# The second layer's modulation computed in the even attention instead of in the routing

## The chip, the cores and the metric

One core of one Trainium2 chip runs the whole two-layer trunk. The metric is the device time in microseconds of one execution, the median of several.

## The reference

Each layer makes six modulation vectors for the latent and for the context stream from the same conditioning vectors, with weights of its own. They depend on nothing that the layers compute, so the second layer's can be made at any time before the second layer starts.

```python
for l in range(DEPTH):                       # DEPTH = 2, D_MODEL = 1024
    mod_lat = jax.nn.silu(c) @ ada_w[l] + ada_b[l]          # ada_w[l]: 1024 x 6144
    mod_ctx = jax.nn.silu(c_ctx) @ ada_w[l] + ada_b[l]
    sh1, sc1, g1, sh2, sc2, g2 = jnp.split(mod_lat[:, None, :], 6, axis=-1)
    ...
    h_lat = rms_norm(x_lat, norm1_g[l]) * (1.0 + sc1) + sh1
    ...                                      # l = 0: attention and gated mixer; l = 1: neighbourhood attention and convolution
    x_lat = x_lat + g1 * (m_lat @ w_out)
    h2_lat = rms_norm(x_lat, norm2_g[l]) * (1.0 + sc2) + sh2
    f_lat = moe_ffn(h2_lat, router_w, router_b, moe_w_gate[l], moe_w_up[l], moe_w_down[l])
    x_lat = x_lat + g2 * f_lat
```

## The kernel before

The stages follow one another with a barrier between them: the first layer's modulation, its projections, the even attention, the routing, the experts, and then the second layer. The even attention goes through ten windows, one for each tile of 128 tokens (a latent tile has 20 steps of scores and values, a context tile 4), and in each window the output product, the norm and the router of the tile before and the queries and maxima of the next are laid between the steps, at places on a scale of 20. All engines follow this one order of events, each in its own queue. The output product and the router share the bank ps_g. The routing is a long chain of small VectorE operations; beside it the second layer's modulation is computed from 24 loads of 1 MB, through ten buffers and three banks, and its result is stored before the barrier. The loads of the first two experts' weights are issued in the routing too, some ahead of and some behind the modulation's.

Of the kernel before, what the change touches and what calls it, by code (L numbers as in the profile page):

```python
# [27 lines left out]
ALU = mybir.AluOpType  # L28
# [97 lines left out]
class ModulationPart:  # L126
# [58 lines left out]

    def finish(self, eng):
        eng.wait_ge(self.stored, 16 * 4 * len(self.sets))


def modulation(nc, k, c, c_ctx, ada_w, ada_b, weights):  # L190
# [1004 lines left out]
class EvenPlan:  # L1195
# [3 lines left out]
    def __init__(self):  # L1199
        self.tiles = [0, 1, 2, LT, 3, 4, 5, LT + 1, 6, 7]  # L1200
        self.steps, self.first, self.last = [], {}, {}
        for i, tile in enumerate(self.tiles):
            for g in range(2):
                self.first[i, g] = len(self.steps)
                self.steps += [(i, g, kt) for kt in self.key_tiles(i)]
                self.last[i, g] = len(self.steps) - 1
        self.events, self.banks, self.drains = [], {}, {}
        self.next_bank, self.uses = 0, [0, 0, 0]
        nt = len(self.tiles)
        for what in self.prepare(0):  # L1210
            self.event(*what)
        for u in range(2):
            self.event('scores', u)
        for i in range(nt):
            a, b = self.first[i, 0], self.last[i, 1] + 1
            side = self.side_work(i)
            for u in range(a, b):
                for what in [x for at, x in side if self.step_of(at, x, b - a) == u - a]:
                    self.event(*what)
                if u + 2 < len(self.steps):  # L1220
                    self.event('scores', u + 2)
                self.event('values', u)
                if u in (self.last[i, 0], self.last[i, 1]):
                    self.event('drain', i, self.steps[u][1])
        for _, what in self.finish(nt - 1):
            self.event(*what)
# [28 lines left out]
    def side_work(self, i):  # L1255
        out = list(self.finish(i - 1)) if i else []
        if i + 1 < len(self.tiles):
            ready = self.prepare(i + 1)
            n = len(ready) - 4
            out += [(0, ready[0]), (0, ready[1])] + [(1 + 16 * j // n, x) for j, x in enumerate(ready[2:-2])]  # L1260
            out += [(18, ready[-2]), (18, ready[-1])]
        return sorted(out, key=lambda x: x[0])

    def event(self, what, *a):
        if what in ('q', 'max', 'shift', 'mixed', 'h'):
# [81 lines left out]
        eng.wait_ge(self.copied, 16 * 96)  # L1347


def attend_even(nc, k, w_out, bias_rows):  # L1350


    plan = EvenPlan()
# [2 lines left out]
    with Phase(nc, "at0") as ph:  # L1356
# [19 lines left out]
        rw_hi, rw_lo = ph.sb("rw_hi", [P, KD, NE], F32R), ph.sb("rw_lo", [P, KD, NE], F32R)  # L1376
        lT = ph.sb("lT", [NE, P])
        bias_rows.place(ph, k)
        ps_s = [ph.ps(f"ps_s{i}", [P, 512]) for i in range(3)]
        ps_t = [ph.ps(f"ps_t{i}", [P, 4, P]) for i in range(3)]  # L1380
        ps_o = ph.ps("ps_o", [P, 512])
# [25 lines left out]
        with nc.Block() as block:  # L1407

            @block.sync
            def _(sp):  # L1410
# [10 lines left out]
                for v in range(2):  # L1421
                    for dst, what in ((gate, G1), (scale2, SC2), (shift2, SH2)):
                        sp.dma_start(dst[:, v, :], k.mod_d[0, v, what * D:(what + 1) * D].partition_broadcast(P)
                                     ).then_inc(S["rows_in"], 16)
                sp.dma_start(rw[:, :, :], k.router_w.rearrange("(c p) e -> p c e", p=P)).then_inc(S["rw_in"], 16)
                for n, (c, half) in enumerate(w.pieces):
                    if n >= w.RAW:
                        sp.wait_ge(w.lo_done, n - w.RAW + 1)
                    dst, src = w.raw[n % w.RAW], w_rows(c)
                    if c < 4:  # L1430
                        for s in range(2):
                            sp.dma_start(dst[s * HD:(s + 1) * HD, :], src[s][:, half * 512:(half + 1) * 512]).then_inc(w.raw_in[n % w.RAW], 16)
                    else:
                        sp.dma_start(dst[:, :], src[:, half * 512:(half + 1) * 512]).then_inc(w.raw_in[n % w.RAW], 16)
                for i in range(nt):
                    t = tiles[i]
                    if i == 0:
                        sp.wait_ge(w.lo_done, len(w.pieces))
                    else:
                        sp.wait_ge(S["x_stored"], 16 * i)  # L1440
                        sp.wait_ge(S["n_scaled"], i)
                        filled(sp, 'mixed', i - 1)
                    sp.dma_start(m[:, :], k.m_d[t * P:(t + 1) * P, :]).then_inc(S["m_in"], 16)
                    sp.dma_start(x[:, :], k.stream_in(t)).then_inc(S["x_in"], 16)
                    if i == 0:
                        load_q(2)
                    if i + 3 < nt:
                        load_q(i + 3)
                    sp.wait_ge(S["x_added"], 2 * (i + 1))
                    sp.dma_start(k.x_d[t * P:(t + 1) * P, :], x[:, :]).then_inc(S["x_stored"], 16)  # L1450
                    sp.wait_ge(S["h_ready"], i + 1)
                    sp.dma_start(k.h_d[t * P:(t + 1) * P, :], h[:, :]).then_inc(S["h_stored"], 16)
                sp.wait_ge(S["x_stored"], 16 * nt)
                sp.wait_ge(S["h_stored"], 16 * nt)

            @block.scalar
            def _(act):
# [98 lines left out]
            def _(dve):  # L1556
# [6 lines left out]
                                                ).then_inc(w.lo_done, 1)  # L1563

                nc.vector.memset(as_f32(k_one[HD:P, :, :]), 1.0).then_inc(S["copied"], 1)
                dve.wait_ge(S["nmx_zero"], 1)
                for ev in plan.events:
                    what, i = ev[0], ev[1]
                    if what == 'values' and i == 1:
                        dve.wait_ge(S["rows_in"], 16 * 7)  # L1570
                        for v in range(2):
                            nc.vector.scalar_tensor_tensor(scale2[:, v, :], scale2[:, v, :], 1.0, gain[:, :], ALU.add, ALU.mult
                                                           ).then_inc(S["rows_ready"], 1)
                        dve.wait_ge(S["rows_ready"], 2)
                        dve.wait_ge(S["rw_hi_done"], 1)
                        nc.vector.tensor_tensor(rw_lo[:, :, :], rw[:, :, :], as_f32(rw_hi[:, :, :]), ALU.subtract).then_inc(S["rw_ready"], 1)
# [75 lines left out]
            def _(pe):  # L1652
# [12 lines left out]
                pe.wait_ge(S["ones_ready"], 1)  # L1665
                for ev in plan.events:
                    what, i = ev[0], ev[1]
                    if what == 'q':
                        g = ev[2]
                        pe.wait_ge(S["q_in"], 16 * (i + 1))  # L1670
                        ps, full = bank(*ev)
# [49 lines left out]
                    elif what == 'out':  # L1721
# [6 lines left out]
                            pe.wait_ge(S["tmp_ready"], 2 * i + half)  # L1728
                        if i and not half:
                            pe.wait_ge(S["router_done"], i)  # L1730
                        cols = slice(half * 512, (half + 1) * 512)
                        split_product(ps_g[:, :], aT_hi, aT_lo, w.hi, w.lo, cols).then_inc(S["g_full"], 1)
                    elif what == 'h':
# [6 lines left out]
                    elif what == 'router':  # L1740
                        if i == 0:
                            pe.wait_ge(S["rw_ready"], 1)
                        for half in range(2):
                            emptied(pe, 'h', i, half)
                        pe.wait_ge(S["tmp_ready"], 2 * (i + 1))
                        split_product(ps_g[0:NE, 0:P], rw_hi, rw_lo, hT_hi, hT_lo, slice(0, P)).then_inc(S["router_full"], 1)
                    elif what == 'logits':
                        pe.wait_ge(S["router_copied"], i + 1)
# [551 lines left out]
def moe(nc, k, keep, l, t, nt):  # L2300
# [8 lines left out]
        k.gates = keep.enter_context(nc.sbuf_tensor("gates", [P, max_blocks(nt) + 1], I32))  # L2309
    with Phase(nc, f"mw{l}") as ph:  # L2310
        raw = RawWeights(ph, t['moe_w_gate'][l], t['moe_w_up'][l], t['moe_w_down'][l])
        route(nc, k, l, nt, raw, t['k_lower'], t['k_count'], t['k_token'], t['k_lane'], t['k_block'], t['ada_w'], t['ada_b'])
        experts(nc, k, l, raw, nt)


# [16 lines left out]
                     ).then_inc(self.d_in, 16)  # L2332


def route(nc, k, l, nt, raw, lower, count, token, lane_row, block_row, ada_w, ada_b):


    with Phase(nc, f"ro{l}") as ph:
# [33 lines left out]
        chain_p, upto_ready = ph.sem("chain_p"), ph.sem("upto_ready")  # L2372
        lists_in, lanes_ready, blocks_ready, slots_full = ph.sem("lists_in"), ph.sem("lanes_ready"), ph.sem("blocks_ready"), ph.sem("slots_full")
        ones_ready = ph.sem("ones_ready")
        part = ModulationPart(ph, k, 1, ada_w, ada_b, 10) if l == 0 else None
        with nc.Block() as block:

            @block.sync
            def _(sp):
# [5 lines left out]
                sp.dma_start(block_no[:, :], block_row[0:most].partition_broadcast(P)).then_inc(lists_in, 16)  # L2385

                raw.load_gu(sp, 0, 0)
                if part:
                    part.load(sp)
                raw.load_d(sp, 0)  # L2390
                raw.load_gu(sp, 1, 1)
                if part:
                    for s in range(len(part.sets)):
                        part.store(sp, s)
                    part.finish(sp)
                sp.wait_ge(consts_in, 64)

            @block.scalar
            def _(act):
                nc.scalar.activation(aff[:, :, :], k.logits[:, 0:nt, :], ACT.Sigmoid).then_inc(aff_done, 1)  # L2400
                if part:
                    part.load_bias(act)

            @block.vector
            def _(dve):
# [84 lines left out]
                if l == 0:  # L2490
                    step(ts(in_block[:, 0, 0:most], ps_slots[:, 0:most], float(NO_ROW - SEQ), 0.0, ALU.add, ALU.is_ge))
                    step(ts(k.gates[:, :], in_block[:, 0, 0:most], 6.0, float(G2), ALU.mult, ALU.add))
                if part:
                    for s in range(len(part.sets)):
                        part.add_bias(dve, s)

            @block.tensor
            def _(pe):
# [12 lines left out]
                        n = j * nt + i  # L2511
                        mm = nc.tensor.matmul(ps_slots[:, :], in_lane[:, n, :], in_block[:, n, :], start=(n == 0), stop=(n == 2 * nt - 1))
                mm.then_inc(slots_full, 1)
                if part:
                    for s in range(len(part.sets)):
                        part.product(pe, s)

            @block.gpsimd
            def _(pool):
# [380 lines left out]
def build(nc, t, out, stop=None):  # L2900
# [27 lines left out]
    with ExitStack() as ctx:  # L2928
# [16 lines left out]
        with ExitStack() as keep:  # L2945
# [8 lines left out]
                             t['b_bs'][0], t['k_rope'])  # L2954
            if stop == 'pe':
                return k
            attend_even(nc, k, t['ev_w_out'][0], BiasRows((t['c_rpb'][0], t['k_rpb_back'][0]), t['k_skew']))
        if stop == 'at0':
            return k
        with ExitStack() as keep:  # L2960
# [37 lines left out]
```

## Time and profile before

| what | before |
|---|---|
| median of 3 runs (lowest to highest) | 2842.38 us (2842.27 to 2843.78) |
| the profiled execution, its span | 2841.47 us, 2839.4 us |
| busy: TensorE, VectorE, ScalarE, GpSimd | 84%, 53%, 34%, 26% |
| read and written in HBM | 423.45 MB, 101.81 MB |
| first and last gated output product of the attention (VectorE, L1621) | 467.2 us, 901.4 us |
| last operation of the attention, first of the routing (VectorE) | 916.10 us, 921.14 us |
| first operation of the experts | 1013.12 us |

The span is the time from the first to the last instruction in the profile of one execution. Rows give a start or a stretch in us from the start of that span, then busy time. A matmul in f32 shows as two records.

### The profile page before, as it was taken

How to read it: one execution, taken by the hardware profiler on the slowest of the kernel's cores; microseconds unless marked ns; L12 is line 12 of the kernel's file. 1: busy time of each engine (PE TensorE's matmuls, PEld its weight loads, DVE VectorE, ACT ScalarE, POOL GpSimd, SP SyncE). 2: the span in 40 equal slices, each digit the busy share in tenths (PEclk: the TensorE clock that was granted, in tenths of full speed). 3: DMA queues.
4: the chain of work that ended last, by engine and by line, in shares of the span. 5: the costliest groups of instructions: out<-in, count | busy, mean ns of one | idle time of the engine just before them, and what ended most of it. 6: DMA issues, size and time to landing. Idle time of an engine off the chain costs nothing. (4 is left out here: it accounts for less than half of the span.)

```text
span 2839.4 us, 31675 instructions
## 1 busy us (share of the span) xinstructions
PE 2382.1 (84%) x10611; PEld 1765.4 (62%) x10612; DVE 1509.5 (53%) x2070; ACT 955.2 (34%) x1254; POOL 746.7 (26%) x719
## 2 busy tenths in 40 slices
PE   5399979989896559999996596994998875999997
PEld 0178845556564148888885474773665654888775
DVE  2245554344342345765563447984775226676774
ACT  1122234333332034544451331112553113454642
POOL 0233313541111013433332124220321431222221
PEclk9999979999898679999998798997999986999998
DMA  9311143454331968878773544344773326778882
GB/s 384 129 38 57 42 130 123 135 160 130 97 85 45 413 235 289 272 262 298 252 226 98 179 149 123 100 119 129 207 183 90 109 80 241 272 252 309 303 287 58
DMA packets 302926, 503.15 MB, mean 177 GB/s; under 512 B 113643, under 2 KB 158433, under 8 KB 296672
## 3 DMA queue, kind: packets, MB, share of 16 engines
q1 hardware_dynamic: 177744, 381.91, 38.8%
q0 software_dynamic: 26176, 81.38, 10.2%
q10 hardware_dynamic: 98896, 38.45, 5.3%
q8 instruction: 62, 1.02, 0.2%
q14 instruction: 48, 0.39, 0.0%
HBM read 423.45 MB, written 101.81 MB: 185 GB/s over the span
## 5 line engine op out<-in xcount | busy, mean ns | idle before, releaser
L2738 DVE TENSOR_TENSOR ex_gu_lo<-mw_gu,ex_gu_hi 128x2048 fp32r<-128x2048 f32 x128 | 287.3, 2287 | 89.6 <-ACT ex_gu_hi L2684 86.6
L2684 ACT ACTIVATE ex_gu_hi<-mw_gu 128x2048 fp32r<-128x2048 f32 x128 | 237.6, 1910 | 133.2 <-PEq L102 125.6
L1711 PE MATMUL at_ps_o<-at_pT,at_v_one 128*128 128x512 f32 x336 | 176.8, 607 | 9.8 <-ACT at_total L1492 9.4
L2820 PE MATMUL ex_ps_g<-ex_gu_hi,ex_xT_hi 128*128 128x512 f32 x408 | 170.0, 417 | 14.5 <-DVE ex_xT_lo L2738 9.7
L2820 PE MATMUL ex_ps_y<-ex_d_hi,ex_hT_hi 128*128 128x512 f32 x408 | 166.4, 408 | 8.6 <-DVE ex_d_lo L2738 7.2
L1480 ACT ACTIVATE at_pT<-at_ps_s 128x512 f32<-128x512 f32 x168 | 99.5, 594 | 209.8 <-PE at_ps_s L1704 209.5
L2820 PE MATMUL ex_ps_g<-ex_gu_hi,ex_xT_lo 128*128 128x512 f32 x408 | 164.8, 404 | 0.0
L2820 PE MATMUL ex_ps_g<-ex_gu_lo,ex_xT_hi 128*128 128x512 f32 x408 | 164.8, 404 | 0.0
L2820 PE MATMUL ex_ps_y<-ex_d_hi,ex_hT_lo 128*128 128x512 f32 x408 | 162.2, 398 | 0.0
L2820 PE MATMUL ex_ps_y<-ex_d_lo,ex_hT_hi 128*128 128x512 f32 x408 | 162.0, 397 | 0.0
L2820 PE MATMUL ex_ps_u<-ex_gu_hi,ex_xT_lo 128*128 128x512 f32 x408 | 161.1, 395 | 0.0
L2820 PE MATMUL ex_ps_u<-ex_gu_hi,ex_xT_hi 128*128 128x512 f32 x408 | 161.1, 395 | 0.0
L2820 PE MATMUL ex_ps_u<-ex_gu_lo,ex_xT_hi 128*128 128x512 f32 x408 | 161.1, 395 | 0.0
L2738 DVE TENSOR_TENSOR ex_d_lo<-mw_d,ex_d_hi 128x2048 fp32r<-128x2048 f32 x64 | 143.7, 2286 | 26.9 <-ACT ex_d_hi L2684 26.9
L1058 DVE SCALAR_TENSOR_TENSOR po_acc<-cv_yT,cv_taps,po_acc 128x512 f32<-128x512 f32 (+1 forms) x120 | 146.3, 1282 | 0.0
L1592 DVE TENSOR_REDUCE at_mx<-at_ps_t 128x1 f32<-128x512 f32 (+1 forms) x168 | 108.5, 677 | 25.9 <-PE at_ps_t L1683 25.1
L2766 DVE SCALAR_TENSOR_TENSOR ex_y<-ex_ps_y,ex_share,ex_gate 128x512 f32<-128x512 f32 x102 | 73.4, 746 | 91.9 <-PE ex_ps_y L2820 53.6
L2684 ACT ACTIVATE ex_d_hi<-mw_d 128x2048 fp32r<-128x2048 f32 x64 | 118.8, 1908 | 6.8 <-DMA mw_d<-in_moe_w_down 6.8
L1683 PE MATMUL at_ps_t<-k_both,at_q_both 128*128 128x512 f32 (+1 forms) x208 | 103.1, 560 | 18.9 <-DVE at_mx L1592 8.9
L2091 PE MATMUL at_ps_o<-at_pT,at_vo 128*128 128x512 f32 (+3 forms) x256 | 114.0, 526 | 1.5 <-ACT at_pT L1914 1.2
L2684 ACT ACTIVATE ex_xT_hi<-ex_ps_x 128x512 fp32r<-128x512 f32 x106 | 57.8, 596 | 164.1 <-PE ex_ps_x L2814 164.0
L2778 DVE TENSOR_TENSOR ex_sg<-ex_sg,ex_ps_u 128x512 f32<-128x512 f32 x51 | 34.8, 682 | 135.5 <-PE ex_ps_u L2820 135.5
(497 smaller groups left out, 5793.1 us busy)
## 6 DMA issues: line engine op xcount, KB each, us to landing
mw_gu<-in_moe_w_gate SPq DMA_DIRECT2D x32, 2048.0 KB, 11.4
mw_gu<-in_moe_w_up SPq DMA_DIRECT2D x32, 2048.0 KB, 20.0
mw_d<-in_moe_w_down SPq DMA_DIRECT2D x32, 2048.0 KB, 10.6
mod_mod_w<-in_ada_w SPq DMA_DIRECT2D x24, 1024.0 KB, 10.9
ro_mod_w<-in_ada_w SPq DMA_DIRECT2D x24, 1024.0 KB, 19.4
edge_d<-rows_d ACTq DMA_DIRECT2D x64, 160.0 KB, 2.8
cw_w_hi<-hT_d SPq DMA_DIRECT2D x20, 512.0 KB, 5.4
at_skew<-in_k_skew POOLq DMA_DIRECT2D x32, 240.0 KB, 4.8
```

The costliest lines, as they stand in the source:

```text
L1058: ins = nc.vector.scalar_tensor_tensor(dst, src, o.taps[:, c, t:t + 1], dst, ALU.mult, ALU.add)
L1480: nc.scalar.activation(pT[u % 3][:, :], ps_s[u % 3][:, :], ACT.Exp).then_inc(S["exp_done"], 1)
L1592: nc.vector.tensor_reduce(mx[:, heads[0]:heads[-1] + 1, c], src.rearrange("p (h t) -> p h t", t=size), AX.X, ALU.max).then_inc(read, 1)
L1683: mm = nc.tensor.matmul(flat[:, n * size:(n + 1) * size], q_both[i % 2][g][:, j * P:(j + 1) * P], k.k0_both[:, g, a:a + size], start=True, ...
L1711: nc.tensor.matmul(ps_o[:, :], v_one[:, kt, g:g + 2, :].rearrange("p a d -> p (a d)"), pT[u % 3][:, :], start=(u == plan.first[i, g]), sto ...
L2091: nc.tensor.matmul(ps_o[g][:, c0 * P:c1 * P], vo[h % 2][:, kt, :, :].rearrange("p a d -> p (a d)"), pT[s % 3][:, 0:n], start=(s == plan.fi ...
L2684: nc.scalar.activation(dst, src, ACT.Copy).then_inc(sem, 1)
L2738: sub = lambda dst, a, b, sem: nc.vector.tensor_tensor(dst, a, as_f32(b), ALU.subtract).then_inc(sem, 1)
L2766: nc.vector.scalar_tensor_tensor(y[:, c], ps_y[i][:, :], share[:, 0:1], gate2[:, c], ALU.mult, ALU.mult).then_inc(y_read[i], 1)
L2778: nc.vector.tensor_tensor(h[:, :], sg[:, :], ps_u[:, :], ALU.mult).then_inc(S["h_ready"], 1)
L2820: mm = nc.tensor.matmul(out, a[:, c, :], b[:, c, cols], start=(c == 0 and j == 0), stop=(c == chunks - 1 and j == 2))
```

## The change

The class ModulationUnits computes the second layer's modulation in 32 units (four sets of 1536 columns, eight units of 128 rows each). A unit is one load of 128x1536 (768 KB) into the one buffer mod_w, four products of 384 columns into four groups of two partitions of ps_g, and one VectorE addition of 128x384 to the running sum mod_row, which begins with the bias. Four units go in each latent window, at places 1, 4, 11 and 14 (in the first window 9, 12, 15 and 18), each addition one place later. All loads go through SyncE's queue between the attention's own. The routing no longer has any of it.

```diff
+class ModulationUnits:
+    C = 384
+    SETS = 4
+    UNITS = SETS * KD
+    def __init__(self, ph, k, l, ada_w, ada_b):
+        self.w = ph.sb("mod_w", [P, 4 * self.C])
+        self.row = ph.sb("mod_row", [P, self.C])
...
+    def group(self, n):
+        return slice(32 * n, 32 * n + 2)
+    def clear(self, dve, bank):
+        self.nc.vector.memset(self.row[:, :], 0.0).then_inc(self.cleared, 1)
+        self.nc.vector.memset(bank[:, 0:self.C], 0.0).then_inc(self.cleared, 1)
+    def load(self, sp, u):
+        s, i = divmod(u, KD)
+        if u:
+            sp.wait_ge(self.used, u)
+        sp.dma_start(self.w[:, :], self.ada_w[self.l, i * P:(i + 1) * P, s * 4 * self.C:(s + 1) * 4 * self.C]).then_inc(self.w_in, 16)
+    def load_bias(self, sp, s):
+        sp.wait_ge(self.cleared, 2)
+        if s:
+            sp.wait_ge(self.stored, 64 * s)
+        for n in range(4):
+            a = (4 * s + n) * self.C
+            sp.dma_start(self.row[self.group(n), :], self.ada_b[self.l, a:a + self.C].partition_broadcast(2)).then_inc(self.b_in, 16)
+    def store(self, sp, s):
+        sp.wait_ge(self.added, KD * (s + 1))
...
+            sp.dma_start(self.k.mod_d[self.l, :, a:a + self.C], self.row[self.group(n), :]).then_inc(self.stored, 16)
+    def product(self, pe, u, bank):
+        pe.wait_ge(self.w_in, 16 * (u + 1))
+        if u:
+            pe.wait_ge(self.added, u)
+        else:
+            pe.wait_ge(self.cleared, 2)
+        for n in range(4):
+            mm = self.nc.tensor.matmul(bank[self.group(n), 0:self.C], self.k.sT[:, u % KD, :], self.w[:, n * self.C:(n + 1) * self.C],
+                                       start=True, stop=True)
+        mm.then_inc(self.used, 1)
+    def add(self, dve, u, bank):
+        dve.wait_ge(self.used, u + 1)
+        if u % KD == 0:
+            dve.wait_ge(self.b_in, 64 * (u // KD + 1))
+        else:
+            dve.wait_ge(self.added, u)
+        self.nc.vector.tensor_tensor(self.row[:, :], bank[:, 0:self.C], self.row[:, :], ALU.add).then_inc(self.added, 1)
@@ class EvenPlan
+        self.windows = [i for i, tile in enumerate(self.tiles) if tile < LT]
...
+        if i in self.windows:
+            for j, at in enumerate((1, 4, 11, 14) if i else (9, 12, 15, 18)):
+                out += [(at, ('mod', i, j)), (at + 1, ('mod_add', i, j))]
...
+    def unit(self, i, j):
+        return 4 * sum(1 for n in self.windows if n < i) + (j if i in self.windows else 0)
@@ def attend_even, sync
+                part.load(sp, 0)
+                part.load_bias(sp, 0)
                 for n, (c, half) in enumerate(w.pieces):
...
+                    if n in (10, 13):
+                        part.load(sp, (n - 10) // 3 + 1)
                 for i in range(nt):
                     if i == 0:
                         sp.wait_ge(w.lo_done, len(w.pieces))
+                        part.load(sp, 3)
+                        part.load(sp, 4)
...
                         load_q(i + 3)
+                    u = plan.unit(i + 1, 0)
+                    own = i + 1 in plan.windows
+                    if own:
+                        part.load(sp, u + 1)
+                        part.load(sp, u + 2)
                     sp.wait_ge(S["x_added"], 2 * (i + 1))
                     sp.dma_start(k.x_d[t * P:(t + 1) * P, :], x[:, :]).then_inc(S["x_stored"], 16)
+                    if own:
+                        part.load(sp, u + 3)
                     sp.wait_ge(S["h_ready"], i + 1)
                     sp.dma_start(k.h_d[t * P:(t + 1) * P, :], h[:, :]).then_inc(S["h_stored"], 16)
+                    if own:
+                        if u + 4 < part.UNITS:
+                            part.load(sp, u + 4)
+                        if (u + 4) % KD == 0:
+                            part.store(sp, u // KD)
+                            if u + 4 < part.UNITS:
+                                part.load_bias(sp, u // KD + 1)
...
+                sp.wait_ge(part.stored, 64 * part.SETS)
@@ vector
+                part.clear(dve, ps_g)
...
+                    if what == 'mod_add':
+                        part.add(dve, plan.unit(i, ev[2]), ps_g)
@@ tensor
+                    if what == 'mod':
+                        if ev[2] == 0 and i >= 2:
+                            pe.wait_ge(S["router_done"], i - 1)
+                        if ev[2] == 2 and i:
+                            pe.wait_ge(S["tmp_ready"], 2 * i)
+                        part.product(pe, plan.unit(i, ev[2]), ps_g)
...
+                        if not half:
+                            pe.wait_ge(part.added, plan.unit(i + 1, 2))
                         split_product(ps_g[:, :], aT_hi, aT_lo, w.hi, w.lo, cols)
...
+                        pe.wait_ge(part.added, plan.unit(i + 1, 4))
                         split_product(ps_g[0:NE, 0:P], rw_hi, rw_lo, hT_hi, hT_lo, slice(0, P))
@@ def route
-        part = ModulationPart(ph, k, 1, ada_w, ada_b, 10) if l == 0 else None
...
                 raw.load_gu(sp, 0, 0)
-                if part:
-                    part.load(sp)
                 raw.load_d(sp, 0)
                 raw.load_gu(sp, 1, 1)
-                if part:
-                    for s in range(len(part.sets)):
-                        part.store(sp, s)
-                    part.finish(sp)
...
-                if part:
-                    part.load_bias(act)
...
-                if part:
-                    for s in range(len(part.sets)):
-                        part.add_bias(dve, s)
...
-                if part:
-                    for s in range(len(part.sets)):
-                        part.product(pe, s)
```

## Rows read from the trace of the kernel before

**Rows 1.** Busy time by stretch: us; busy of each engine; clock, DMA share, GB/s.

```profile
600.00:680.00 80.00, 74.99 (x304) 49.95 (x303) 33.59 (x55) 27.96 (x50) 33.31 (x37) 1.00 0.56 148
...
975.00:1013.00 38.00, 15.09 (x76) 0.96 (x72) 5.50 (x8) 0.00 (x0) 0.00 (x0) 0.59 0.94 376
```

**Rows 2.** Timeline of the routing's end: start and duration in us, engine, operation.

```profile
954.36 0.18 DVE L2492 TENSOR_SCALAR gates<-ro_in_block 128x37 int32<-128x37 f32 x1
...
981.09 1.04 PE L168 MATMUL ro_mod_acc<-ro_mod_w,sT 128*2 128x512 f32 x8 [0.94 <-DMA ro_mod_w<-in_ada_w]
...
983.88 1.89 PE L168 MATMUL ro_mod_acc<-ro_mod_w,sT 128*2 128x512 f32 x8 [1.75 <-DMA ro_mod_w<-in_ada_w]
...
1013.12 0.52 POOL L2655 MEMSET ex_y<- 128x512 f32 x1 [79.97 <-POOLq L102]
```

**Rows 3.** DMA issues from 900 to 1030 us: count, size, median us to landing.

```profile
ro_mod_w<-in_ada_w SPq DMA_DIRECT2D x24, 1024.0 KB, 19.4
...
x_d<-at_x SPq DMA_DIRECT2D x1, 512.0 KB, 2.6
```

More of the change, by code:

```diff
@@ L187, in finish @@
         eng.wait_ge(self.stored, 16 * 4 * len(self.sets))
+class ModulationUnits:
[3 more added lines that the diff above has]
+    def __init__(self, ph, k, l, ada_w, ada_b):
+        self.nc, self.k, self.l, self.ada_w, self.ada_b = ph.nc, k, l, ada_w, ada_b
+        self.w = ph.sb("mod_w", [P, 4 * self.C])
+        self.row = ph.sb("mod_row", [P, self.C])
+        self.w_in, self.used, self.added = ph.sem("mod_w_in"), ph.sem("mod_used"), ph.sem("mod_added")
+        self.b_in, self.stored, self.cleared = ph.sem("mod_b_in"), ph.sem("mod_stored"), ph.sem("mod_cleared")
+    def group(self, n):
[18 more added lines that the diff above has]
+        for n in range(4):
+            a = (4 * s + n) * self.C
+            sp.dma_start(self.k.mod_d[self.l, :, a:a + self.C], self.row[self.group(n), :]).then_inc(self.stored, 16)
[5 more added lines that the diff above has]
+            pe.wait_ge(self.cleared, 2)
+        for n in range(4):
+            mm = self.nc.tensor.matmul(bank[self.group(n), 0:self.C], self.k.sT[:, u % KD, :], self.w[:, n * self.C:(n + 1) * self.C],
[8 more added lines that the diff above has]
+        self.nc.vector.tensor_tensor(self.row[:, :], bank[:, 0:self.C], self.row[:, :], ALU.add).then_inc(self.added, 1)
@@ L1347, in finish, with attend_even @@
         eng.wait_ge(self.copied, 16 * 96)
-def attend_even(nc, k, w_out, bias_rows):
+def attend_even(nc, k, w_out, bias_rows, ada_w, ada_b):
     plan = EvenPlan()
@@ L1378, in attend_even @@
         bias_rows.place(ph, k)
+        part = ModulationUnits(ph, k, 1, ada_w, ada_b)
         ps_s = [ph.ps(f"ps_s{i}", [P, 512]) for i in range(3)]
@@ L1667, in _ @@
                     what, i = ev[0], ev[1]
-                    if what == 'q':
+                    if what == 'mod':
[4 more added lines that the diff above has]
+                        part.product(pe, plan.unit(i, ev[2]), ps_g)
+                    elif what == 'q':
                         g = ev[2]
@@ L2311, in moe @@
         raw = RawWeights(ph, t['moe_w_gate'][l], t['moe_w_up'][l], t['moe_w_down'][l])
-        route(nc, k, l, nt, raw, t['k_lower'], t['k_count'], t['k_token'], t['k_lane'], t['k_block'], t['ada_w'], t['ada_b'])
+        route(nc, k, l, nt, raw, t['k_lower'], t['k_count'], t['k_token'], t['k_lane'], t['k_block'])
         experts(nc, k, l, raw, nt)
@@ L2332, in load_d, with route @@
                      ).then_inc(self.d_in, 16)
-def route(nc, k, l, nt, raw, lower, count, token, lane_row, block_row, ada_w, ada_b):
+def route(nc, k, l, nt, raw, lower, count, token, lane_row, block_row):
     with Phase(nc, f"ro{l}") as ph:
@@ L2956, in build @@
                 return k
-            attend_even(nc, k, t['ev_w_out'][0], BiasRows((t['c_rpb'][0], t['k_rpb_back'][0]), t['k_skew']))
+            attend_even(nc, k, t['ev_w_out'][0], BiasRows((t['c_rpb'][0], t['k_rpb_back'][0]), t['k_skew']),
+                        t['ada_w'], t['ada_b'])
         if stop == 'at0':
```

## The prediction

> Where the work goes now, the even attention, TensorE sets the pace: it is busy for 75.0 of 80 us at the full granted clock, VectorE for 33.6 [rows 1]. Where the work comes from, the routing, TensorE is idle most of the time and the DMA engines are full (share 0.94) [rows 1]: there the stage waits for 24 MB of modulation weights.
>
> Removed: the routing's own chain on VectorE ends at 954.36 + 0.18 = 954.5 us, yet the experts start at 1013.1 us [rows 2]. Only modulation stands between: its units, its sums, its twelve small stores. Without it the three weight loads of the experts (10 MB, at the 376 GB/s of rows 1 about 27 us from 920) land before 950, so the barrier can fall about 1 us after the chain: 57 us are taken off the path.
>
> Added: 32 units on a TensorE that is nearly full. A unit of 4 x 512 columns took 1.04 us warm, 1.89 us at the low clock [rows 2]. With 384 columns that is about 0.8 us, and with the change from full-array products and back I take 0.9 to 1.0: 32 of them cost about 30 us. VectorE has room for the 32 sums. The single buffer adds waits: a store of 512 KB lands in 2.6 us [rows 3], so a load of 768 KB should land in about 4 us, while units stand two or three steps apart at about 3 us each. Most loads are hidden; a few are not, where an x store or a q load stands ahead in the queue. In the first window the loads of m, x and the next q come only after the fourth unit, which should make TensorE wait once by 3 to 5 us. I take 6 us for all waits.
>
> Sum: 2842 - 57 + 30 + 6 = 2821.
>
> The strongest way to no gain or a loss: loads land as late as in the full routing (19.4 us [rows 3]) or as units interrupt the products the clock falls, so that a unit costs 1.9 us; 32 x 1.9 = 61 us and the waits then give 2852.
>
> Predicted 2820 us, range 2806 to 2836; faster by over 0.2% 0.88, within 0.2% 0.06, slower 0.06.

## The result, and the profile after

The change made the kernel faster, by far less than forecast.

| what | before | after |
|---|---|---|
| median of 20 runs (lowest to highest) | 2840.61 us (2835.41 to 2844.57) | 2833.86 us (2826.86 to 2841.81) |
| ratio, 95% interval | | 0.9977 [0.997, 0.9985] |
| span of the profiled execution | 2839.4 us | 2827.3 us |
| last logits of the attention | 916.1 us | 965.8 us |
| first operation of the experts | 1013.1 us | 1004.9 us |
| from there to the end | 1826.3 us | 1822.4 us |

In the two traces the attention ends 49.7 us later, and from its last logits to the experts it takes 39.1 us instead of 97.0, 57.9 less. That leaves 8.2 us. The other 3.9 us between the two spans lie behind the experts' start, where the kernels are alike; single executions spread more than that, and the medians are 6.8 us apart.

The routing's end after, as in [rows 2]: the chain's last operation, and the experts, which start 1.0 us after its end.

```profile
1003.69 0.18 DVE L2594 TENSOR_SCALAR gates<-ro_in_block 128x37 int32<-128x37 f32 x1
...
1004.88 0.52 POOL L2751 MEMSET ex_y<- 128x512 f32 x1 [22.41 <-POOLq L102]
```

A unit in the attention, from the groups of the tile at_ps_g (lowest, median and highest ns of one record, first and last start in us), and its addition:

```profile
L245 PE MATMUL at_ps_g<-at_mod_w,sT x256: 484/485/844, 423.1 to 918.5; 128*2 128x384 f32 x128
...
L256 DVE TENSOR_TENSOR at_mod_row<-at_ps_g,at_mod_row x32: 484/547/558, 428.2 to 919.0; 128x384 f32<-128x384 f32 x32
```

What TensorE waited for in the attention after (from the waits of 400 to 967 us: sum in us, times, longest). The first and the fourth of these lines are new; before, the wait for the queries was 0.2 us.

```profile
PE at_ps_g L245 <- DMA at_mod_w<-in_ada_w: 13.5, 9, 3.8
PE at_ps_t L1791 <- DVE at_mx L1694: 8.9, 11, 1.7
PE at_ps_o L1819 <- ACT at_total L1591: 8.5, 9, 2.1
...
PE at_ps_t L1781 <- DMA at_q_in_sb<-q_d: 3.7, 1, 3.7
```

Behind five of these ten waits for loads, those of 2.0 us and more, TensorE's granted clock is at its lower level for 3 to 7 us. Busy time by stretch, columns as in [rows 1] (the clock is the third number from the end): first window 1 and window 2 before, cut at the logits that end a window,

```profile
448.00:498.50 50.50, 47.37 (x203) 31.48 (x203) 23.03 (x37) 18.47 (x33) 24.16 (x27) 1.00 0.36 114
498.50:545.40 46.90, 44.92 (x190) 29.12 (x191) 13.54 (x22) 18.92 (x34) 28.90 (x36) 1.00 0.48 153
```

then windows 1, 2, 4 and 5 after:

```profile
455.00:516.70 61.70, 54.83 (x234) 34.30 (x235) 25.33 (x41) 17.62 (x31) 27.66 (x32) 0.92 0.49 147
516.70:574.20 57.50, 50.94 (x222) 30.55 (x223) 15.28 (x26) 19.14 (x34) 27.62 (x32) 0.94 0.62 195
...
618.20:676.90 58.70, 54.16 (x238) 33.33 (x239) 25.18 (x42) 19.25 (x34) 28.89 (x33) 0.97 0.71 205
676.90:731.60 54.70, 52.42 (x238) 32.34 (x239) 25.04 (x42) 19.25 (x34) 9.11 (x8) 1.00 0.63 186
```

Window 2 grew by 10.6 us, window 4 by 7.0, window 5 by 3.0. Window 5 has four units like windows 1, 2 and 4; its waits for loads come to 0.4 us and its clock is 1.00. So four units that hardly wait cost 3.0 us, and what windows 2 and 4 have on top, 7.6 and 4.0 us, is waiting (5.0 and 2.7 us) and low clock.

Inside window 4, a wait of 2.00 us for a load, and what follows it in TensorE's timeline:

```profile
662.67 0.83 PE L245 MATMUL at_ps_g<-at_mod_w,sT 128*2 128x384 f32 x8 [2.00 <-DMA at_mod_w<-in_ada_w]
663.43 0.50 PE L1811 MATMUL at_ps_s<-at_q_both,k_both 128*128 128x512 f32 x1
...
664.12 1.91 PE L1819 MATMUL at_ps_o<-at_pT,at_v_one 128*128 128x512 f32 x2
...
668.75 1.02 PE L1819 MATMUL at_ps_o<-at_pT,at_v_one 128*128 128x512 f32 x2
```

The same values product takes 1.91 us at 664 and 1.02 at 668: half the clock, for some 3 us.

The wait of 3.8 us in window 2 and its load: SyncE issues the load as soon as the buffer is free, and it lands in 8.1 us. Below it, the load for the same place of window 5, which lands in 4.4. The lines are from the DMA views of 551.6 to 559.6 us and of 714.0 to 718.4 us: what GpSimd's queue (q0) and SyncE's (q1) moved meanwhile, as packets, MB and share of the 16 DMA engines, and the load with its time to landing. In the second stretch GpSimd's queue moved nothing.

```profile
q0 software_dynamic: 289, 0.90, 42.3%
q1 hardware_dynamic: 144, 0.79, 35.7%
...
at_mod_w<-in_ada_w SPq DMA_DIRECT2D x1, 768.0 KB, 8.1
```

```profile
q1 hardware_dynamic: 144, 0.79, 59.0%
...
at_mod_w<-in_ada_w SPq DMA_DIRECT2D x1, 768.0 KB, 4.4
```

### The profile page after: what moved, and what is told of

Read it like the earlier page. It is cut to its first block and busy times, and to the rows that moved or that the text cites. A ratio compares the mean times of both kernels' runs of the same rounds, so it can differ in the third digit from the quotient of the medians.

```text
span 2827.3 us, 31926 instructions
## 1 busy us (share of the span) xinstructions
PE 2384.0 (84%) x10675; PEld 1766.3 (62%) x10676; DVE 1516.9 (54%) x2092; ACT 956.8 (34%) x1254; POOL 751.5 (27%) x719
```

## The experiments

All four kernels were timed beside the kernel before, whose median was 2841.45 us in these runs. Two of them change the second layer's modulation, and with it how the second layer's tokens fall to the experts; their whole times are then those of another amount of expert work, and only the stages are read.

The stages are read from one trace of each kernel. "Span of routing" is the time from the last logits to the experts' start; the last column goes from there to the second layer's first multiplication of queries and keys by their norm's gains, all in us.

| kernel | last logits | experts start | span of routing | experts' start to the second layer's first norm product |
|---|---|---|---|---|
| before | 916.1 | 1013.1 | 97.0 | 732.3 |
| the change | 965.8 | 1004.9 | 39.1 | 733.4 |
| one load only | 941.0 | 980.2 | 39.2 | 733.1 |
| two buffers | 948.9 | 988.0 | 39.0 | 735.2 |
| queries ahead | 957.7 | 996.9 | 39.2 | 733.9 |
| routing bare | 918.5 | 957.3 | 38.8 | 734.0 |

The kernel before and the one with the bare routing have the same attention, and their last logits lie 2.4 us apart. So a difference of one or two us between two of these traces is not to be read.

### e1_one_load

```diff
     def load(self, sp, u):
         if u:
-            sp.wait_ge(self.used, u)
+            return
...
     def product(self, pe, u, bank):
-        pe.wait_ge(self.w_in, 16 * (u + 1))
+        pe.wait_ge(self.w_in, 16)
```

> Of the 32 loads of the units only the first is made, and every unit works on what it brought; products and additions all stay, so the modulation of the second layer is not computed rightly. Theory (waits for the one buffer's loads, and the clock that falls after them, make about 25 of the 50 us that the attention grew; 32 undisturbed units cost 24 us): the attention's last logits come at 939 to 943 us instead of 965.8, TensorE's granted clock is 1.00 again in the stretches of windows 2 and 4, and the kernel takes 2806 to 2812 us. Rival (the units themselves cost it: the change between small and full products, the bank shared with the output product, the additions on VectorE): last logits stay at 960 to 966 us and the kernel at 2829 to 2836 us.

Last logits at 941.0 us, 24.9 later than before: 0.78 us for a unit (22.5 and 0.70 against the other trace of the attention without units). The clock in windows 1, 2 and 4 is 1.00:

```profile
448.00:502.00 54.00, 51.20 (x235) 31.75 (x234) 24.89 (x40) 18.62 (x34) 25.36 (x29) 1.00 0.34 101
502.00:552.00 50.00, 48.40 (x222) 29.51 (x222) 15.11 (x25) 19.04 (x34) 28.25 (x33) 1.00 0.50 154
...
596.40:651.10 54.70, 52.57 (x238) 32.30 (x238) 25.05 (x41) 19.15 (x34) 25.20 (x30) 1.00 0.61 157
```

The whole took 2852.75 us (ratio 1.0045 [1.0031, 1.006]), which neither side foresaw: both had overlooked that the second layer's routing follows from its modulation. The second layer's experts had more blocks to do (the experts' weighted sums on VectorE ran 106 times instead of 102, two for a block), and from their start to the kernel's end it took 512.7 us instead of 469.2 before. On the stage in dispute the theory holds and the rival, units that are dear in themselves, falls.

### e2_two_buffers

```diff
-        self.w = ph.sb("mod_w", [P, 4 * self.C])
+        self.w = [ph.sb(f"mod_w{i}", [P, 4 * self.C]) for i in range(2)]
...
     def load(self, sp, u):
+        n = u if u < 1 else u + 1          # one unit ahead
+        if n < self.UNITS:
+            self.fill(sp, n)               # waits for used >= n - 1, loads into w[n % 2]
...
@@ attend_even: room for the second buffer
-        gain, sums, total, aT = ph.sb("gain", [P, D]), ...
+        gain = part.w[1][:, 0:D]           # the gain is dead before unit 1 is loaded
-        junk = ph.sb("junk", [P, D], mybir.dt.bfloat16)
+        junk = ph.alias("junk", m, [P, D], mybir.dt.bfloat16)
...
+                    if n == 6:
+                        sp.wait_ge(S["rows_ready"], 2)
+                        part.fill(sp, 1)
```

> The units get a second buffer, and each load is issued one unit earlier at the same points of the queue; nothing is left out. Theory of the waits: those of TensorE for the units' loads (13.5 us) go to under 2 us, the clock in windows 2 and 4 is 0.99 or 1.00, the wait of about 4 us for the queries of the third tile stays, last logits at 943 to 949 us, the kernel 2811 to 2819 us. Rival (the units themselves): as with one buffer, last logits at 960 to 966, 2829 to 2836 us. Second rival (the extra 25 MB of traffic delays the attention's other transfers whatever the buffer): waits move to other loads, last logits at 955 or later.

2821.25 us, ratio 0.9932 [0.9915, 0.9948], above the 2811 to 2819 expected. Last logits at 948.9, within what was expected of the waits. No matmul of a unit waits for its load any more, all 256 records take 484 to 487 ns, and windows 2 and 4 are at full clock though the DMA engines are busier than with one buffer:

```profile
449.00:510.20 61.20, 54.33 (x239) 33.85 (x238) 25.35 (x41) 19.39 (x34) 24.66 (x28) 0.94 0.52 167
510.20:560.20 50.00, 48.40 (x222) 29.52 (x223) 15.10 (x26) 19.03 (x34) 28.36 (x34) 1.00 0.68 213
...
604.50:659.20 54.70, 52.56 (x238) 32.28 (x238) 25.03 (x41) 19.14 (x34) 24.52 (x29) 1.00 0.74 211
```

Windows 2 and 4 take 50.0 and 54.7 us, just as with one load only. So in these windows the same traffic and the same units leave nothing beyond the units' own 3 us; what the one buffer added was waiting. The wait for the queries stays, 5.0 us, and window 1 is still at 0.94.

The whole gained less than the stage: 12.6 us at the medians against 16.9 at the last logits. In the traces 4.7 us are given back between the first layer's experts' start and the second's (1361.2 us against 1356.5 with one buffer); no run shows why.

### e3_q_ahead

```diff
                     if i == 0:
                         sp.wait_ge(w.lo_done, len(w.pieces))
                         part.load(sp, 3)
-                        part.load(sp, 4)
...
                     if i == 0:
                         load_q(2)
+                        part.load(sp, 4)
```

> One buffer as in the change, but in the first window the loads of m, x and the queries of the third tile are issued ahead of the fifth unit's load. Theory: this takes away one wait of 3.7 us and the low clock behind it, 4 to 7 us in all: last logits at 959 to 962 us, the kernel 2827 to 2830 us. Rival (the fifth unit's load, now behind 1.3 MB, is what is waited for instead): no change, 2832 to 2836 us.

2826.56 us, ratio 0.9955 [0.9938, 0.9971], just under the 2827 to 2830 expected. Last logits at 957.7, 8.1 earlier than with the change: a little more than expected. The wait for the queries is gone, window 1 is at 1.00, and the waits for the one buffer are still there:

```profile
PE at_ps_g L245 <- DMA at_mod_w<-in_ada_w: 13.8, 9, 3.8
```

```profile
448.00:506.10 58.10, 53.54 (x241) 32.69 (x240) 25.06 (x41) 19.67 (x35) 26.08 (x30) 1.00 0.54 167
506.10:563.70 57.60, 51.04 (x222) 30.63 (x223) 15.33 (x26) 19.14 (x34) 29.16 (x35) 0.94 0.61 199
```

Window 1 ends 10.6 us earlier than with the change, and 2.5 of that are lost again in later windows. More went than the wait of 3.7 us and the low clock right behind it: the two waits for the buffer at the end of window 0 and of window 1 are still 2.5 and 2.3 us long, but here no low clock follows them, as it did behind those of 2.2 and 2.9 us with the change. The values product behind the second one runs at full speed:

```profile
493.46 0.83 PE L245 MATMUL at_ps_g<-at_mod_w,sT 128*2 128x384 f32 x8 [2.29 <-DMA at_mod_w<-in_ada_w]
...
494.79 1.02 PE L1819 MATMUL at_ps_o<-at_pT,at_v_one 128*128 128x512 f32 x2
```

So a wait of this length is followed by the low clock in one place and not in another. What decides it, no run shows.

### e4_routing_bare

```diff
@@ route, on the kernel before
-        part = ModulationPart(ph, k, 1, ada_w, ada_b, 10) if l == 0 else None
+        part = None
...
+                if l == 0:
+                    for v in range(2):
+                        sp.dma_start(k.mod_d[1, v, :], ada_b[1, :]).then_inc(only_bias, 16)
```

> The kernel before, with the second layer's modulation left out of the routing (two copies of 24 KB of the bias stand in its place, so that the rows exist) and put nowhere else. Theory: the routing's own chain and the weights of the first experts are all that is left, experts start at 955 to 957 us instead of 1013.1, and the kernel takes 2781 to 2786 us, 57 to 58 less than before: the removal is worth what the two traces say, and nothing of it is given back behind. Rival (the experts lose part of it again, by a colder TensorE or by weights that land later): 2790 us or more.

The experts start at 957.3 us, 38.8 behind the last logits instead of 97.0, so 58.2 us are gone, and the first layer's experts and what stands behind them up to the second layer's norm take 734.0 us against 732.3: at most 2 us are given back. The whole took 2799.57 us (ratio 0.9854 [0.9838, 0.9871]), above the 2781 to 2786 expected. By the whole alone the rival (2790 us or more) would stand. But here too the second layer's experts had more to do (104 weighted sums against 102), and the trace has the difference there: from the first layer's experts' start to the second's it is 1358.0 us against 1357.1 before, and behind that 482.8 against 469.2. So the removal is worth what the stage says.

### The sum

The kernels with units split the 49.7 us by which the attention grew, in two ways that agree to 0.2 us, which is closer than the 2.4 us between two traces of one attention give reason to expect. Units alone: 24.9. The wait for the queries and the clock behind it: 965.8 - 957.7 = 8.1 with one buffer, 948.9 - 941.0 = 7.9 without its waits. The waits for the one buffer and the clock behind them: 965.8 - 948.9 = 16.9, and 957.7 - 941.0 = 16.7.

## Why the prediction was wrong in size

The direction was right and the time, 2833.86 us, lies in the range given; the gain, 6.8 us at the median, is less than a third of the 22 forecast. The main cause: with one buffer for the moved work's weights, TensorE waits in the attention for loads that have too little time, and after the longer waits it mostly runs for a while at half clock. Waits and clock together cost 24.8 us, where 6 had been allowed. With a second buffer, and each load issued one unit earlier, the kernel took 2821.25 us (0.9932 [0.9915, 0.9948] of the time before).

Below, a unit is one of the 32 pieces of moved work: one load, four small products, one addition. A window is the attention's work on one tile of 128 tokens; four units stand in a window, at places 1, 4, 11 and 14 of 20.

- **The removal, 57 us: right.** The forecast took the time from the end of the routing's own chain to the experts' start. In the trace after, the stretch from the last logits to the experts is 57.9 us shorter. With the modulation only taken out of the routing it is 58.2 us shorter, and the first layer's experts behind it take no more than 2 us longer.
- **What a unit costs TensorE, 0.9 to 1.0 us: a little high.** With only the first unit's load made, so that no unit waited for one, the attention became 24.9 us longer, 0.78 us for each of the 32. Two traces of an attention without units end 2.4 us apart; against the later one it is 0.70. Eight records of 485 ns overlap within 0.83 us, and no loss shows from going over to small products and back. The Trainium skill, "TensorE: Matmul & The Clock Gate", part 3 on packing small matmuls, says that products whose results go to different groups of 32 partitions run at the same time in the array; the trace agrees (8 x 485 ns in 0.83 us).
- **Waits of 6 us in all: the step that failed.** TensorE waited 17.2 us, and with what followed the waits cost 24.8. The step missed twice.
  First, the time a load has against the time it takes. The forecast put the units two or three places apart at about 3 us each, so 6 to 9 us. But a window of 51.7 us with 20 places has 2.6 us for a place on average, and its two long output products of about 5.6 us do not stand between places 1 and 4 or 11 and 14: there an undisturbed unit comes 5.2 to 6.1 us after the last one. The load can be issued only when the one buffer is free, 0.9 us after that unit's start, so it has 4.3 to 5.2 us. It was forecast to land in 4 us and does so in 4.2 to 4.6 us where it is quick, so there is no slack. Where it is slow, TensorE waits: the waits of 2.9, 3.8 and 2.0 us in windows 1, 2 and 4 are each for the load of place 14, which landed in 7.8, 8.1 and 7.0 us; for the same place in windows 5 and 6 it took 4.4 and 4.3 us. In the three slow cases GpSimd's queue was moving tables in the same time, with 41 to 44% of the DMA engines against 29 to 36% for SyncE's, and in the two quick ones it moved nothing (ScalarE's queue had 19 and 31% there). For these three the cause that the forecast named, a store of x ahead in the queue, is not it: that store was issued 3 us ahead of the load in window 5 too. That the tables make the loads late is read from the traces and was not tried by itself. One more long wait, 2.2 us in window 0, has another reason: SyncE's queue stood 4.3 us for the split of the output weights before it could issue the load, which then landed in 4.3 us. All waits for the buffer come to 13.5 us, nine of them.
  The Trainium skill, "DMA: Bandwidth & Descriptors", section on the anatomy of one DMA, puts a transfer from GpSimd's queue at about 2 us and its bytes at 436 GB/s. An estimate from that page for 768 KB is 3.8 us; these loads go through SyncE's queue and took 4.2 to 8.1 us from the second unit's on, and the measurement decides.
  Second, the clock. The forecast put the low clock only in its worst case, as units at half speed. But all units ran at full speed save two (0.89 and 1.46 us instead of 0.83); what slowed down were the products behind a wait. With one buffer TensorE is busy 2.5 us longer in window 2 (50.94 against 48.40 us) and 1.6 us longer in window 4 (54.16 against 52.56) than with two, for the same products. In the sum, the 13.5 us of waits for the buffer cost 16.8 us, and the 3.7 us for the queries cost 8.0.
- **The wait for the queries in the first window, 3 to 5 us: right, and its price was missed.** It was 3.7 us. With those loads put ahead of the fifth unit's the attention ended 8.1 us earlier, and the clock of the window in which it stands went from 0.92 to 1.00. Part of that is not this wait's own price: the two long waits for the one buffer before and behind it, which had been followed by half clock, stayed 2.5 and 2.3 us long, and now no low clock followed them.
- **The sum.** 24.9 + 24.8 - 57.9 = -8.2 us in the trace, against 30 + 6 - 57 = -21.

Here is the wait for the queries in the changed kernel, and the products next to it as busy time by stretch from 452 us on (the last three numbers are the granted clock, the share of the DMA engines and GB/s):

```profile
457.19 1.97 PE L1781 MATMUL at_ps_t<-ident,at_q_in_sb 128*128 128x128 f32 x8 [3.73 <-DMA at_q_in_sb<-q_d]
```

```profile
452.00:456.00 4.00, 1.46 (x4) 0.49 (x3) 0.00 (x0) 1.78 (x3) 0.00 (x0) 0.93 0.98 397
456.00:460.00 4.00, 2.81 (x11) 2.62 (x12) 0.79 (x2) 1.19 (x2) 0.00 (x0) 0.50 0.03 8
460.00:464.00 4.00, 4.00 (x16) 1.57 (x15) 4.00 (x6) 0.60 (x1) 0.00 (x0) 0.69 0.41 131
464.00:468.00 4.00, 4.00 (x14) 2.25 (x14) 3.17 (x6) 1.30 (x3) 0.00 (x0) 1.00 0.61 197
```

The engine goes idle at full clock (0.93), begins again at half (0.50), and is back at full only from 464 us on. Before, the same eight transposes took 1.09 us at 448 us, here 1.97. The Trainium skill, "TensorE: Matmul & The Clock Gate", on the clock's oscillation in real kernels, describes this: a wait for a load drops the clock, and the products behind it run cold. By that, waits are to be counted at more than their length. The changed kernel's trace agrees for its five waits of 2.0 to 3.8 us; with the queries' loads put ahead, two of the four such waits that were left (2.3 and 2.5 us) left the clock at full.

## What to carry to other kernels

When work with its own loads is slipped into a stage that one engine fills, cost the waits by the distance between two uses of the buffer, read at the very places where they will stand and not from the stage's average, against the landing time in that stage's traffic; with one buffer the whole load has to fit between two uses. On TensorE even a wait of 2 to 4 us can be paid for twice, by its length and by the half clock behind it, though not every one is; so a second buffer, even one found by laying it over something dead, or an order of issue that lets the urgent load go first, can be worth more than the arithmetic that was moved. And where data steer later work, a kernel that leaves out a result is to be read by its stages, not by its whole time.

## What the runs showed of the hardware

A wait of TensorE of only 2.00 us, out of dense work at full clock, was followed by some 3 us at half clock (the values product 1.91 us, then 1.02 again); one of 3.7 us by a granted clock of 0.50 and 0.69 in the two stretches of 4 us around and behind its end. Waits of 2.29 and 2.54 us in the kernel with the queries' loads put ahead left it at 1.00 (the values product behind the first took 1.02 us), so the length of the wait alone does not tell. A load of 768 KB through SyncE's queue landed in 4.2 to 4.6 us at the median of each window from window 6 on, and three of them in 7.0 to 8.1 us while GpSimd's queue had 41 to 44% of the DMA engines. Going between products over the full array and packed ones of two columns cost nothing that shows: four products of 384 columns in f32 lengthened the attention by 0.70 to 0.78 us, beside 0.83 us of their own busy time.
